# Low halves of the branch weights made by VectorE in one operation, in a two-layer hybrid encoder trunk

**Profile.** How to read it: one execution, slowest core, us unless ns; L and a number is a source line. 1 busy time by engine, 2 the same in 40 slices (tenths; PEclk the granted TensorE clock), 3 DMA queues, 4 the chain that set the end, 5 groups by cost and what they waited for, 6 DMA issues and landing times.

```text
span 2112.4 us, 25508 instructions
## 1 busy us (share of the span) xinstructions
PE 1922.4 (91%) x9941; PEld 1579.4 (75%) x9941; DVE 1341.0 (63%) x1301; ACT 1136.3 (54%) x987; POOL 644.8 (31%) x556
## 2 busy tenths in 40 slices
PE   2899988969999699889969999999999999999993
PEld 0787777857777588777748888888888888888882
DVE  1566474241011567584248888888888898888884
ACT  2442324434333363224337777777777777777773
POOL 4454409957777275319920000000000000000000
PEclk9999999989999799989989999999999999999997
DMA  8237616538786242206438999999999999999991
GB/s 308 82 122 277 227 41 212 187 108 312 288 306 241 79 140 100 100 21 238 161 149 316 377 370 361 365 381 374 365 348 390 375 364 374 355 378 375 381 367 71
DMA packets 126640, 548.47 MB, mean 260 GB/s; under 512 B 10329, under 2 KB 13441, under 8 KB 77361
## 3 DMA queue, kind: packets, MB, share of 16 engines
q1 hardware_dynamic: 118704, 527.47, 67.0%
q10 hardware_dynamic: 7232, 17.20, 2.3%
q0 software_dynamic: 576, 2.10, 0.3%
HBM read 541.44 MB, written 5.29 MB: 259 GB/s over the span
## 4 chain that ended last, share of the span: by engine, by line
PE 80%; DVE 8%; ACT 3%; DMA 3%; POOL 2%; issue 2%; ACTq 0%; DVEq 0%; POOLq 0%
PE bank L700 78%; DVE work L1630 3%; PE bank L704 2%; POOL wsplit L645 2%; DMA ring<-in_w_in_dram 1%; DMA brt<-in_b_router_dram 1%; DVE work L1727 1%; ACT wsplit L1192 1%; DVE work L1653 1%; DVE xs L1630 0%; ACT work L1221 0%; DVE st L1999 0%; DVE act L1630 0%; ACTq L1231 0%; DVE work L1725 0%
## 5 line engine op out<-in xcount | busy, mean ns | idle before, releaser
L700 PE MATMUL bank<-wsplit,hT 128*128 128x512 f32 (+1 forms) x3648 | 853.6, 391 | 16.5 <-POOL wsplit L645 14.3
L700 PEld LDWEIGHTS bank<-wsplit,hT 128*128 128x128 f32 x3648 | 676.9, 189 | 165.6 <-POOL wsplit L645 17.2
L645 POOL TENSOR_TENSOR wsplit<-ring,wsplit 128x512 fp32r<-128x512 f32 (+1 forms) x424 | 563.7, 1366 | 397.3 <-ACT wsplit L1192 397.3
L700 PE MATMUL bank<-wsplit,act 128*128 128x512 f32 x2088 | 496.7, 395 | 14.5 <-DVEq L1689 12.5
L2180 DVE TENSOR_TENSOR wsplit<-ring,wsplit 128x2048 fp32r<-128x2048 f32 x192 | 439.8, 2292 | 78.0 <-ACT wsplit L1531 78.0
L700 PEld LDWEIGHTS bank<-wsplit,act 128*128 128x128 f32 x2088 | 392.5, 189 | 108.0 <-DVEq L1689 13.7
L1531 ACT ACTIVATE wsplit<-ring 128x2048 fp32r<-128x2048 f32 x192 | 368.2, 1919 | 137.2 <-PE bank L700 137.0
L2180 DVE TENSOR_TENSOR wsplit<-work,wsplit 128x2048 fp32r<-128x2048 f32 x144 | 329.5, 2291 | 49.2 <-ACT wsplit L1531 49.2
L1531 ACT ACTIVATE wsplit<-work 128x2048 fp32r<-128x2048 f32 x144 | 276.2, 1919 | 104.2 <-PE bank L700 104.2
L1192 ACT ACTIVATE wsplit<-ring 128x2048 fp32r<-128x2048 f32 (+1 forms) x106 | 199.4, 1894 | 244.0 <-PE bank L700 130.9
L658 POOL DMA_INDIRECT work<-expert_rows,row_no x4 | 4.1, 1036 | 989.5 <-issue 989.5
(11 more groups left out here) (251 smaller groups left out, 1083.6 us busy)
## 6 DMA issues: line engine op xcount, KB each, us to landing
ring<-in_w_e_dram SPq DMA_DIRECT2D x192, 1024.0 KB, 6.5
work<-in_w_e_dram SPq DMA_DIRECT2D x144, 1024.0 KB, 6.6
ring<-in_w_ada_dram SPq DMA_DIRECT2D x42, 1024.0 KB, 6.6
ring<-in_w_in_dram SPq DMA_DIRECT2D x40, 1024.0 KB, 5.1
ring<-in_w_mg_dram SPq DMA_DIRECT2D x24, 1024.0 KB, 4.9
ring<-in_w_d_dram SPq DMA_DIRECT2D x20, 1024.0 KB, 7.9
ring<-in_w_br_dram SPq DMA_DIRECT2D x12, 1024.0 KB, 4.9
work<-in_w_d_dram SPq DMA_DIRECT2D x10, 1024.0 KB, 7.9
```

What stands on the lines that cost most here:

```text
L645: ins = pool.tensor_tensor(w[:, 1, kk], mslot(SLOT[n])[:, kk, 0:width], w[:, 0, kk].bitcast(F32), ALU.subtract)
L700: return pe.matmul(o, a, b, start=start, stop=stop, skip_group_check=True, **kw)
```

**Starting point.**

- median of 3 runs (lowest, highest): 2116.28 us (2114.4, 2120.12)
- profiled execution: own time, span: 2114.12 us, 2112.4 us
- granted TensorE clock in it, share of full: 0.966
- PE busy: 1922.4 us (91%)
- DVE busy: 1341.0 us (63%)
- ACT busy: 1136.3 us (54%)
- POOL busy: 644.8 us (31%)
- chain that ended last: PE 80%, DVE 8%, ACT 3%, DMA 3%, POOL 2%, issue 2%

**Computes.**

```python
    branches = (y_a, y_b, y_c)
    merged = jax.nn.sigmoid(h @ w_mg[0] + b_mg[0]) * (branches[0] @ w_br[0])
    for g in range(1, N_BRANCH):
        merged = merged + jax.nn.sigmoid(h @ w_mg[g] + b_mg[g]) * (branches[g] @ w_br[g])
    return merged @ w_o
```

**Modification.** The low half of a `br` slab is made by VectorE, in one operation of 128 x 2048 that increments a new semaphore `low_dve`. All other low halves stay with GpSimd, which skips the `br` slabs. VectorE makes the first branch slab's low half of a layer just ahead of `y_low(0)`, and each other one after the two bias additions of its stage. TensorE's and the DMA queue's waits follow the table that `low_makers` returns.

```diff
--- before.py
+++ after.py
@@ -214,13 +214,17 @@
 
 def low_makers(slabs):
 
-    made, out, w = 0, [], []
+    made, count, out, w = 0, {"low_pool": 0, "low_dve": 0}, [], []
     for (kind, *where), _, freed in slabs:
-        if kind != "ada":
+        if kind == "ada":
+            out.append(freed)
+        else:
             made += 1
-        out.append(freed if kind == "ada" else ("low_pool", made))
+            who = "low_dve" if kind == "br" else "low_pool"
+            count[who] += 1
+            out.append((who, count[who]))
         w.append(made)
-    return out, {"low_pool": made}, w
+    return out, count, w
 
 
 SMALLS = 10 * 16
@@ -2012,12 +2016,20 @@
                     for t in range(NT):
                         chain(tt(o[:, t, :], o[:, t, :], z[:, t, :]))
                         v.sem_inc(S("y_branch"), 1)
+                def branch_low(g, hf):
+                    n = plan.need[("br", l, g, hf, 0)] - 1
+                    v.wait_ge(S("high_ready"), highs[n])
+                    w = wsplit[:, (highs[n] - 1) % SPLITS]
+                    v.tensor_tensor(w[:, 1], mslot(SLOT[n]), w[:, 0].bitcast(F32), ALU.subtract) \
+                        .then_inc(S("low_dve"), 1)
+
                 def y_low(g):
                     for t in range(NT):
                         key = ("yT", l, g, t)
                         d = yT[g][:, :, :, t * P:(t + 1) * P]
                         low(key, "yT_high", l * 6 + 2 * g + t + 1, h4(job(key)[:]), d[:, 0], d[:, 1], "yT_ready")
 
+                branch_low(0, 0)
                 y_low(0)
                 y_low(1)
 
@@ -2030,6 +2042,8 @@
                             chain(tt(mg_s[t], b[:], bmg[g][:, hf * W512:(hf + 1) * W512], ALU.add))
                             fr(("mg", l, g, hf, t))
                             v.sem_inc(S("mgsum_ready"), 1)
+                        if (g, hf) != (0, 0):
+                            branch_low(g, hf)
                         for t in range(NT):
                             v.wait_ge(S("mgate_ready"), l * 12 + m + 1)
                             b = job(("br", l, g, hf, t))
```

**Effect.** Run time went up by 0.70%.

The changed kernel took 2131.13 us (median of 4 runs, 2128.43 to 2133.41), the kernel before 2115.34 us beside it (4 runs). The ratio is 1.0070, 95% interval 1.0049 to 1.0092: slower by about 15.8 us (10.4 to 19.5 by the interval). The profiled execution took 2129.83 us with a span of 2128.1 us, against 2112.4 us of span before; its granted TensorE clock was 0.947 against 0.966.

A forecast was written before the change was run, and what follows sets the result against it. The prediction took TensorE to bound the merge stages, waiting for VectorE once a layer. To 2116.3 us it added 8 for the two first operations and 1 for the ten others: 2125.3 us, range 2118 to 2130.

The forecast's parts named there:

- GpSimd is not on the path, so taking its work away gives nothing there: Merge stages: TensorE runs without pausing for a low half, nothing waits on GpSimd, so moving its slabs removes nothing.
- The first operation moves everything behind it: Ahead of `y_low(0)` in each layer: VectorE's new operation delays `y_low`, the branch matmuls and all behind by about 4.0 us.
- Its price of 4.0 us a layer: First branch slab's operation on VectorE: 2.29 us with GpSimd idle, 1.77 times as long beside it; 8.0 us for two layers.
- The ten others at 0.1 us each: Later branch slabs, after the second gate sum: low half ready at about 355.2, needed at 355.1; 1 us in all.
- The prediction's strongest way to end not slower: Before 332.3, GpSimd without the branch slab leaves VectorE's last three products undisturbed, giving back the 2.3 us added: 2116 us.

**Why the prediction was right in kind and too low in size.**

**The cause.** The change made the kernel 15.8 us slower, mainly because one 128 x 2048 subtraction a layer was put on VectorE directly in front of the operation that TensorE was waiting for. That cost 6.0 us of delay and, through it, 5.1 us of TensorE's clock; ten further such operations that came 0.2 us late cost 4.6 us. Moving that one operation behind the awaited one, with all twelve still on VectorE, brought the kernel to 4.5 us over the kernel before (2120.09 against 2115.64 us).

**"GpSimd is not on the path, so taking its work away gives nothing there."** Right for the merge from its first branch slab on. No TensorE wait there was for GpSimd before, and this part of the merge took 85.95 us with GpSimd making all low halves and 85.95 us with VectorE making ten of them early. All the low halves that the change takes from GpSimd are used there. But the prediction also said that TensorE runs through the merge without a pause for a low half, and that is misread. Ahead of the first branch slab it stood still for a gate slab's, 4.61 us in layer 0:

```profile
321.09 9.87 PE L700 MATMUL bank<-wsplit,hT 128*128 128x512 f32 x32 [4.61 <-POOL wsplit L645]
```

In layer 0 the chain that ended last ran through VectorE's products at this place, so the wait cost nothing. In layer 1 it ran through the low half itself and the matmuls that waited for it:

```profile
940.77 8.48 POOL wsplit L645 x4
949.29 9.84 PE bank L700 x32
```

So GpSimd was on the path there, with a slab that the change leaves to it. It also lengthened VectorE's products, such as one of 128 x 1024 from 1.23 to 2.18 us.

**"The first operation moves everything behind it."** The prediction had VectorE's new operation hold back the low half of the transposed tiles, and with it TensorE's first branch slab. This mechanism was right. TensorE's wait went from 2.03 to 4.97 us in layer 0, and with only the two first operations of the layers on VectorE the merges were 10.9 us longer than before.

**Its price of 4.0 us a layer: 2.29 us alone, times 1.77 for running beside GpSimd.** Too high. The operation took 3.13 us, and the branch came 3.0 us later, 6.0 us in both layers against 8.0 forecast. GpSimd was indeed at work all through it, as forecast. The step that failed is the scaling. A VectorE product of 128 x 1024 took 2.18 us beside GpSimd and 1.23 alone, 0.95 more; the 128 x 2048 operation took 3.13 and 2.29, 0.84 more. The surcharge doesn't grow with the length: it follows what is left of the GpSimd operation that is running when VectorE's begins. At 333.94, when VectorE's operation began, GpSimd was in the first of these two operations of the changed kernel (its timeline alone, windows 333.3:334.8 and 335:338):

```profile
333.21 1.72 POOL L649 TENSOR_TENSOR wsplit<-ring,wsplit 128x512 fp32r<-128x512 f32 x1
```

```profile
334.88 3.32 POOL L649 TENSOR_TENSOR wsplit<-ring,wsplit 128x512 fp32r<-128x512 f32 x1
```

The first ended at 334.93, 0.99 us after VectorE's began. The second took 3.32 us where one takes 1.26 undisturbed (5.04 for four), and ended 1.1 us behind VectorE's end at 337.07. The page "SBUF — State Buffer" of the Trainium skill (section "Who interferes with whom") says why: VectorE with two inputs in SBUF and a GpSimd operation that reads SBUF take turns at a shared port, each for a whole instruction. The trace agrees with that on both sides: VectorE waits once, for the rest of one GpSimd quarter, and the next quarter waits for VectorE.

**What was left out: the clock.** The prediction moved the first branch's matmuls as a block of unchanged length. They took 8.28 us instead of 5.78, since the granted clock was 0.50 from 339.2 to 344. TensorE had been idle for 4.97 us. With 16 throwaway matmuls in the wait the branch still came 3.0 us late, but at a clock of 1.00 its 24 matmuls took 5.78 us. The other profiles fit: in the four branches behind 4.73 to 5.03 us of idling (the changed kernel, and the one with only the first operations on VectorE) the 24 matmuls took 8.25 to 8.37 us. In the eight behind 1.55 to 2.03 us (the kernel before, and the three in which VectorE makes nothing ahead of the awaited operation) they took 5.77 to 5.79 us in seven and 7.39 in one. This term, put at nothing without a reason, is the largest that was missing: 5.1 us in both layers.

**The ten others at 0.1 us each.** The mechanism, a low half just in time, was right; its size was five times too small. VectorE's operation took 2.77 to 2.84 us, since each began 0.6 to 0.7 us before the end of a GpSimd quarter, and ended 0.2 us behind the last high matmul, which is a wait of 0.23 us. At 2.29 us, its time alone, it would have been in time, by an estimate from these rows (359.42 + 2.29 = 361.71, against 362.08 for the end of the high matmuls). The wait costs more than itself: the 8 matmuls behind it took 2.13 us, where 24 without a break take 5.67 and the first 16 of them 3.83. Each stage lost about 0.5 us, 4.6 in all against 1.0. Put ahead of the gate sums, where VectorE is idle, the ten cost nothing.

**The prediction's strongest way to end not slower** asked for GpSimd to be idle while VectorE made its last three products ahead of the new operation, each of which would then be shorter. It wasn't: the next gate slab's high half was ready at 328.40 (326.48 + 1.92), ahead of those products' end at 333.80, and they took as long as before.

**The sum.** Forecast 8 + 1 = 9 us; by the timelines 6.0 + 5.1 + 4.6 = 15.7 us. The clock (5.1) and the ten others (3.6) were missing, and the price that was 2.0 us too high hid a part of it. The median of 2131.13 us lies 1.1 us above the stated range of 2118 to 2130; either missing term alone is more than that, and the interval of the measured loss (10.4 to 19.5 us) reaches into the range.

**What stays open.** With the ten made early and the first left to GpSimd the kernel was 3.5 us faster than before (ratio 0.9976, interval 0.9965 to 0.9988), and its profile doesn't show why. Its merges were no shorter: behind the first branch they took the same 85.95 us, and in layer 0 the step from the first branch to the next gate slab took 7.22 us instead of 5.62. All that lies outside the two merges took 1882.5 us in its profile and 1885.3 in that before, but over the profiles of the seven kernels this rest varies from 1880.1 to 1890.2 us, so a single profile can't place 3.5 us. One piece that differs is a run of 448 matmuls in layer 1's mixers, which took 67.82 us where before it took 69.97. The chains of the two kernels, the one before first:

```profile
799.17 69.97 PE bank L700 x448
```

```profile
800.66 67.82 PE bank L704 x448
```

The granted clock of the first 20 us at that place was 0.90 before and 1.00 there, behind the same 3.0 us of idling. Why it came back sooner wasn't tried. That it hangs on chance in part is seen in the same kernel. Its first branch, behind the usual 2.03 us of idling, took 7.39 us, against 5.78 before:

```profile
336.55 7.39 PE L704 MATMUL bank<-wsplit,act 128*128 128x512 f32 x24 [2.03 <-DVEq L1693]
```

**What to carry to other kernels.**

Before work is moved to an engine with idle time, look at what that engine does at the very spot: idle time elsewhere is no help if the new operation stands in front of the one that the bottleneck waits for. Put it behind the awaited operation, or into the gap before its inputs arrive; here the first was worth 11 us by the medians, the second 4.7 us by the timelines. When a wait of the matmul engine grows, price the matmuls behind it again at the clock that they will be granted, and count a short wait inside a dense run at more than its length (0.5 us for 0.23 here). When two engines disturb each other, look at what is left of the other's operation at the start, and don't multiply by a ratio.

**What the runs showed of the hardware that was not expected.**

- A growth of TensorE's idle time from 2.03 to 4.97 us (2.9 us) cost almost as much again in the matmuls behind it: 2.5 us on 24 matmuls, at a granted clock of 0.50. Useless matmuls in the gap gave it back.
- A wait of 0.23 us between two groups of matmuls lengthened the run by 0.5 us; the weight loads stood idle for 0.66 us there:

```profile
362.31 1.70 PEld L704 LDWEIGHTS bank<-wsplit,act 128*128 128x128 f32 x8 [0.66 <-DVE wsplit L2023]
362.31 2.13 PE L704 MATMUL bank<-wsplit,act 128*128 128x512 f32 x8 [0.23 <-DVE wsplit L2023]
```

- VectorE and GpSimd, both subtracting in SBUF, delayed each other by a piece for each operation, not by a ratio. VectorE's 128 x 2048 subtraction took 2.29 us alone; beside GpSimd it took longer by what was left of the running GpSimd operation, less about 0.15 us:

| kernel, start of VectorE's operation | left of GpSimd's operation | VectorE's took | more than alone |
|---|---|---|---|
| changed, 333.94 | 0.99 | 3.13 | 0.84 |
| ten early, 345.98 | 0.82 | 2.96 | 0.67 |
| changed, 359.42 | 0.68 | 2.84 | 0.55 |
| ten others late, first left to GpSimd, 980.02 | 0.33 | 2.48 | 0.19 |
| ten early, 363.79 | none ran | 2.29 | 0 |

- GpSimd's side of it: four quarters of a low half took 7.11 us instead of 5.04 under one such VectorE operation.
